# A hybrid attention and retention step on eight cores: values, two modulation blocks and the first scores placed inside the head pipeline

## What was changed

The 12 value groups (`v_group`) are emitted in steps 9 to 23 of the head pipeline, one to a step, and take their banks from `aux_ring`, which shrinks from four banks to three; bank 7 is that of the modulation blocks. Two modulation blocks (4 and 5 of layer 0) are fed one multiplication at a time between those of the projections of the pipeline; every later block moves forward by two places, and layer 0's MLP has ten blocks instead of twelve. The first six score steps are emitted in steps 26 to 31 of the pipeline, on banks 0 to 3, while the pipeline's own items use banks 4 to 7 from step 24 on. The cache and the held-back weight blocks are fetched from step 8 instead of 19. The squares of tile 1 come later, in three steps. Further: the two halves of the last token tile get dependency tokens and an `rsr` buffer of their own at the end (`split_last`); the head-tail pieces at MLP entry begin after the first group instead of the second; three of the eight chunks of the norm of tile 2 are scaled on VectorE instead of one; the copies of the retention states all go to ScalarE.

```diff
@@ -461,6 +461,7 @@
...
                 tiny_q.append(fin)
+                tiny_q.extend([lambda: None] * 12)
             else:
@@ -475,18 +476,30 @@
...
+    half_x = []
+    half_h = []
+
+    def split_last():
+        for k in range(8):
+            for dst, src in ((half_x, b_xT[k][2]), (half_h, b_hT[k][2])):
+                b = Buf(f"half{k}_{len(dst)}")
+                b.w = src.w
+                b.r = list(src.r)
+                dst.append(b)
+
     def tile_norm(l, wn, t, sqv=None, c0=0, w=512):
...
         cs = slice(c0, c0 + w)
-        ru = t + 1
+        ru = 0 if c0 else t + 1
         sqs = {}
+        xbuf = lambda kc: half_x[kc] if c0 else b_xT[kc][t]
...
             def f():
-                sqs[kc] = (hT[:, kc, sl], b_hT[kc][t]) if sqv is None else sqv()
-                act(sqs[kc][0], xT[:, t, kc, cs], AF.Square, [b_xT[kc][t]], [sqs[kc][1]])
+                sqs[kc] = (hT[:, kc, sl], half_h[kc] if c0 else b_hT[kc][t]) if sqv is None else sqv()
+                act(sqs[kc][0], xT[:, t, kc, cs], AF.Square, [xbuf(kc)], [sqs[kc][1]])
             return f
@@ -502,7 +515,7 @@
...
                     g_ = gsT[:, l, wn, kc, n:n + 1]; sh = modT[:, l, wsh * 8 + kc, n:n + 1]
-                    if kc != 3:
+                    if kc not in ((1, 4, 7) if t == 2 else (3,)):
                         act(hT[:, kc, sl], tmr[:, u, :], AF.Identity, [b_tm[u], b_gs[l][wn], b_mod[l][wsh]], [b_hT[kc][t]], bias=sh, scale=g_)
@@ -511,10 +524,10 @@
...
                 for kc in kcs:
-                    x_ = xT[:, t, kc, cs]; xb = b_xT[kc][t]
+                    x_ = xT[:, t, kc, cs]; xb = xbuf(kc)
                     stt(x_, x_, fngt[:, kc:kc + 1], rsr[:, ru, cs], ALU.mult, ALU.mult, [xb, b_rs[ru], b_const], [xb])
                 k0 = kcs[0]
-                S.dma("sp", o_yT[:, t, k0:k0 + 2, cs], xT[:, t, k0:k0 + 2, cs], reads=[b_xT[k][t] for k in kcs], chan=b_xd[t])
+                S.dma("sp", o_yT[:, t, k0:k0 + 2, cs], xT[:, t, k0:k0 + 2, cs], reads=[xbuf(k) for k in kcs], chan=b_xd[t])
             return f
@@ -602,9 +615,9 @@
...
         A["b_ckb"] = S.dma_buf("ckb")
-        A["b_cvb"] = S.dma_buf("cvb")
-        A["P_ring"] = Ring(range(12)); A["qn_ring"] = Ring(range(4)); A["t1_ring"] = Ring([(tmr[:, 0, :], b_tm[0]), (tmr[:, 1, :], b_tm[1]), (A["t1c"], Buf("t1c"))])
-        A["main_ring"] = Ring([0, 1, 2, 3]); A["aux_ring"] = Ring([4, 5, 6, 7])
+        A["b_cvb"] = S.dma_buf("cvb"); A["b_cvc"] = S.dma_buf("cvc"); A["b_V0"] = Buf("V0")
+        A["P_ring"] = Ring(list(range(4, 12)) + list(range(4))); A["qn_ring"] = Ring(range(4)); A["t1_ring"] = Ring([(tmr[:, 0, :], b_tm[0]), (tmr[:, 1, :], b_tm[1]), (A["t1c"], Buf("t1c"))])
+        A["main_ring"] = Ring([0, 1, 2, 3]); A["aux_ring"] = Ring([4, 5, 6])
         A["ntm_ring"] = Ring([(A["scr"][:, i * 512:(i + 1) * 512], A["b_ntm"][i]) for i in range(2)]
@@ -621,8 +634,8 @@
...
         for hh in range(2):
-            S.dma("pool", A["V"][:, 0:4, hh, 0:128], d_cv[:, hh * 128:(hh + 1) * 128].rearrange("(c p) n -> p c n", p=128), writes=[A["b_V"][0]],
-                  chan=A["b_cvb"])
+            S.dma("pool", A["V"][:, 0:4, hh, 0:128], d_cv[:, hh * 128:(hh + 1) * 128].rearrange("(c p) n -> p c n", p=128),
+                  writes=[A["b_V"][0] if hh else A["b_V0"]], chan=A["b_cvb"] if hh else A["b_cvc"])
@@ -640,6 +653,8 @@
...
                            [blk.buf, b_hT[kc][t]], [b_ps[bk]], inc=(kc == 7))
+                        if tiny_q and kc < 7:
+                            tiny_q.pop(0)()
                     u = sq_ring.next()
@@ -697,23 +712,26 @@
...
-    def v_proj(blk):
-        ensure(blk)
-        sv = v8(wsl[:, blk.slot, :])
-        nvst = A["scr"][:, 1024:2048].rearrange("p (j c) -> p j c", j=4)
-        for tc in range(12):
+    def v_group(blk, tc):
+        def f():
+            ensure(blk)
+            sv = v8(wsl[:, blk.slot, :])
+            nvst = maskt[:].rearrange("p a n -> p (a n)")[:, 0:1024].rearrange("p (j c) -> p j c", j=4)
             t = tc // 4
-            bk = bank_ring.next()
+            bk = A["aux_ring"].next()
             for kc in range(8):
...
                    [blk.buf, b_hT[kc][t]], [b_ps[bk]], inc=(kc == 7))
+                if tiny_q and kc < 7:
+                    tiny_q.pop(0)()
             if tc < 8:
-                evac(A["V"][:, 4 + tc, :, 0:128], ps[:, bk, 0:256].rearrange("p (h n) -> p h n", h=2), [b_ps[bk]], [A["b_V"][1 + t]])
-            else:
-                cp("dve", nvst[:, tc - 8, :], ps[:, bk, 0:256], [b_ps[bk]], [A["b_scr"][2], A["b_scr"][3]])
-                cp("act", A["V"][:, 4 + tc, :, 0:128], nvst[:, tc - 8, :].rearrange("p (h n) -> p h n", h=2), [A["b_scr"][2], A["b_scr"][3]], [A["b_V"][3]])
-        if True:
-            S.dma("sp", o_nv.rearrange("(j p) c -> p j c", p=128), nvst, reads=[A["b_scr"][2], A["b_scr"][3]], chan=A["b_scr"][2])
+                cp("dve", A["V"][:, 4 + tc, :, 0:128], ps[:, bk, 0:256].rearrange("p (h n) -> p h n", h=2), [b_ps[bk]], [A["b_V"][1 + t]])
+                return
+            cp("dve", nvst[:, tc - 8, :], ps[:, bk, 0:256], [b_ps[bk]], [b_early[0], b_early[1]])
+            cp("act", A["V"][:, 4 + tc, :, 0:128], nvst[:, tc - 8, :].rearrange("p (h n) -> p h n", h=2), [b_early[0], b_early[1]], [A["b_V"][3]])
+            if tc == 11:
+                S.dma("sp", o_nv.rearrange("(j p) c -> p j c", p=128), nvst, reads=[b_early[0], b_early[1]], chan=A["b_scr"][2])
+        return f
@@ -794,7 +812,7 @@
...
                     mm(ps[:, ob, o0:o0 + 129], A["P24"][:, p0:p0 + 128], A["V"][:, kc, kvh, 0:129], i == 0, i == nk_ - 1,
-                       [vbuf(kc), A["b_V1"], A["b_P24"][2 * u + i % 2]], [b_ps[ob]], inc=(i == nk_ - 1 or x == hi - 1))
+                       [vbuf(kc), A["b_V0"], A["b_V1"], A["b_P24"][2 * u + i % 2]], [b_ps[ob]], inc=(i == nk_ - 1 or x == hi - 1))
                     if tiny_q and x % 4 == 3:
@@ -862,8 +880,8 @@
...
             x_ = xT[:, t, o, c0:c0 + w]
-            stt(x_, ps[:, bk, 0:w], modT[:, l, wg * 8 + o, n:n + 1], x_, ALU.mult, ALU.add,
-                [b_ps[bk], b_mod[l][wg], b_xT[o][t]], [b_xT[o][t]])
+            xb = half_x[o] if c0 else b_xT[o][t]
+            stt(x_, ps[:, bk, 0:w], modT[:, l, wg * 8 + o, n:n + 1], x_, ALU.mult, ALU.add, [b_ps[bk], b_mod[l][wg], xb], [xb])
         return f
@@ -904,7 +922,7 @@
...
                     ev(oc, t, bk)
-                for p_ in mix([lambda oc=oc, t=t: grp(oc, t) for t in range(3) for oc in range(4)], head_tail, 1):
+                for p_ in mix([lambda oc=oc, t=t: grp(oc, t) for t in range(3) for oc in range(4)], head_tail, 0):
                     p_()
@@ -953,6 +971,8 @@
...
         steps.append(drain)
+        if parts:
+            steps.append(split_last)
         out, tail = w2_last()
@@ -1177,7 +1197,7 @@
...
                 sg, sgb = R["stage"].next()
-                cp("dve" if d else "act", sg, ps[:, bk, :], [b_ps[bk]], [sgb])
+                cp("act", sg, ps[:, bk, :], [b_ps[bk]], [sgb])
                 S.dma("sp", o_ns[s_, d, h], sg, reads=[sgb], chan=R["b_ns"][u])
@@ -1417,18 +1437,39 @@
...
         NX[b_ + 4] = [n0_stat(t)]
+        if t == 1:
+            NX[b_] = []
+            NX[b_ + 1] = []
+            NX[b_ + 2] = [n0_sq(t, (0, 1, 2), ("act",))]
+            NX[b_ + 3] = [n0_sq(t, (3, 4, 5), ("act",))]
+            NX[b_ + 4] = [n0_sq(t, (6, 7), ("act",)), n0_stat(t)]
         NX[b_ + 5] = [n0_xr(t, (0, 1, 2), ("dve",)), n0_md(t, (0, 1, 2), True), n0_xr(t, (3, 4, 5), ("dve",)), n0_md(t, (3, 4, 5), True),
                       n0_xr(t, (6, 7), ("dve",)), n0_md(t, (6, 7), True)]
-    NX[19] = [attn_hold_off]
-    for s_, cur in enumerate(pipeline_steps([it[:5] for it in qitems], [0, 1, 2, 3, 4])):
+    def rebank():
+        A["main_ring"].items = [4, 5, 6]
+        A["aux_ring"].items = [7]
+        drain()
+    att, att_last = attention_steps()
+    exq = [mod_blk(0, hb, spread=True) for hb in range(4, 4 + 2)]
+    NX.setdefault(8, []).append(attn_hold_off)
+    for i, s_ in enumerate((9, 10, 11, 12, 14, 15, 16, 18, 20, 21, 22, 23)):
+        NX.setdefault(s_, []).append(v_group(bkv, i))
+    for i, e_ in enumerate(exq):
+        NX.setdefault((12, 21)[i], []).extend([drain, e_])
+    NX.setdefault(23, []).append(rebank)
+    NX.setdefault(24, []).append(lambda: release(bq0))
+    NX.setdefault(25, []).extend(att[0:2])
+    NX.setdefault(28, []).append(lambda: release(bq1))
+    NX.setdefault(30, []).append(lambda: release(bkv))
+    for i in range(6):
+        NX.setdefault(26 + i, []).append(att[2 + i])
+    for s_, cur in enumerate(pipeline_steps([(it[0], it[1], it[2], it[4], it[3]) for it in qitems], [0, 1, 2, 4, 3])):
         steps.extend(cur)
...
             steps.extend(NX[s_])
-    steps.append(lambda: v_proj(bkv))
-    steps.append(lambda: (release(bq0), release(bq1), release(bkv)))
     marks['qkv_done'] = len(steps)
-    att, att_last = attention_steps()
```

(12 more changed lines are left out.)

## What the kernel has to compute

```python
for i in range(DEPTH):                      # DEPTH = 2
    mc = adaln_params(c_ctx[None, :], w_mod[i], b_mod[i])   # silu(c) @ w_mod + b, six parts
    ms = adaln_params(c, w_mod[i], b_mod[i])
    hp = modulate(rms_norm(xp, norm_g[i, 0]), mc[0], mc[1])
    hs = modulate(rms_norm(xs, norm_g[i, 0]), ms[0], ms[1])
    if i % N_MIXERS == 0:
        qp, kp, vp = attn_qkv(hp, attn_w_qkv[j], attn_q_norm[j], attn_k_norm[j], False)
        op = block_attention(qp, kp, vp) @ attn_w_o[j]
        qs, ks_, vs = attn_qkv(hs, attn_w_qkv[j], attn_q_norm[j], attn_k_norm[j], True)   # rotary
        k_all = jnp.concatenate([cache_k[:, j], ks_], axis=1)
        v_all = jnp.concatenate([cache_v[:, j], vs], axis=1)
        os_ = block_attention(qs, k_all, v_all) @ attn_w_o[j]
    else:
        op, sf, sb = retention_mixer(hp, ...)      # chunkwise scans, both directions
        os_, _, _ = retention_mixer(hs, ...)
    xp = xp + mc[2] * op
    xs = xs + ms[2] * os_
    hp = modulate(rms_norm(xp, norm_g[i, 1]), mc[3], mc[4])
    hs = modulate(rms_norm(xs, norm_g[i, 1]), ms[3], ms[4])
    xp = xp + mc[5] * sq_relu_mlp(hp, mlp_w1[i], mlp_w2[i])
    xs = xs + ms[5] * sq_relu_mlp(hs, mlp_w1[i], mlp_w2[i])
y_prompt = rms_norm(xp, final_norm_g); y_sample = rms_norm(xs, final_norm_g)
```

## Baseline

| what | value |
|---|---|
| time, median of 3 runs | 1369.76 us (lowest 1369.71) |
| the profiled execution, its own time | 1370.53 us |
| its span, slowest core (all eight: 1358.6 to 1369.0) | 1369.0 us |
| TensorE (PE) busy | 1238.8 us, 90% |
| VectorE (DVE) busy | 744.7 us, 54% |
| ScalarE (ACT) busy | 553.7 us, 40% |
| GpSimd (POOL) busy | 155.7 us, 11% |
| chain of work that ended last, share of PE | 77% |

### Profiler output for the unedited kernel

How to read it: one execution, slowest core, us unless ns; L and a number is a source line. 1 busy time by engine, 2 the same in 40 slices (tenths; PEclk the granted TensorE clock), 3 DMA queues, 4 the chain that set the end, 5 groups by cost and what they waited for, 6 DMA issues and landing times.

```text
span 1369.0 us, 22039 instructions; the slowest of 8 cores (1358.6 to 1369.0 us)
## 1 busy us (share of the span) xinstructions
PE 1238.8 (90%) x7570; PEld 644.4 (47%) x7570; DVE 744.7 (54%) x1255; ACT 553.7 (40%) x831; POOL 155.7 (11%) x248
## 2 busy tenths in 40 slices
PE   1587789899899999997999989898999999999994
PEld 1232467654344444443455656655434444444443
DVE  3276233346466556663565646464664566655655
ACT  1487589846311221112474545453552111122132
POOL 3154000000000000000004232332000000000000
PEclk9988999999999999998999999999999999999998
DMA  9903513403451355546211222314135233232013
GB/s 180 245 10 58 112 33 74 83 1 78 112 92 32 73 97 108 94 91 105 50 32 30 79 43 66 77 33 89 36 62 106 49 62 55 39 62 48 15 62 123
DMA packets 20700, 99.18 MB, mean 72 GB/s; under 512 B 3184, under 2 KB 6256, under 8 KB 10992
## 3 DMA queue, kind: packets, MB, share of 16 engines
q0 software_dynamic: 11696, 75.01, 30.5%
q1 hardware_dynamic: 8896, 22.77, 4.8%
HBM read 161.24 MB, written 11.53 MB: 126 GB/s over the span
## 4 chain that ended last, share of the span: by engine, by line
PE 77%; DVE 7%; DMA 6%; ACT 5%; issue 4%; POOL 1%; DVEq 0%; ACTq 0%; SPq 0%; POOLq 0%
PE ps L296 76%; ACT arena L307 3%; DMA xT<-xin 2%; DMA wsl<-wqkv 2%; DVE arena L311 1%; ACT hT L307 1%; DVE tmr L311 1%; PE ps L299 1%; DMA nv<-arena 1%; DVE xT L320 1%; DMA wsl<-w 1%; DVE rsr L311 1%; DVE smallt L1225 1%; ACT rsr L307 0%; DVE arena L320 0%
## 5 line engine op out<-in xcount | busy, mean ns | idle before, releaser
L296 PE MATMUL ps<-hT,wsl 128*128 128x512 bf16 x2544 | 587.7, 386 | 25.2 <-ACT hT L307 13.6
L307 ACT ACTIVATE arena<-ps 128x512 f32<-128x512 f32 (+2 forms) x332 | 250.7, 768 | 502.2 <-PE ps L296 487.1
L296 PE MATMUL ps<-arena,wsl 128*128 128x512 bf16 (+1 forms) x1920 | 411.5, 369 | 6.8 <-DMA wsl<-w 5.8
L296 PEld LDWEIGHTS ps<-hT,wsl 128*128 128x128 bf16 x2544 | 249.7, 99 | 328.0 <-issue 54.0
L320 DVE SCALAR_TENSOR_TENSOR xT<-ps,modT,xT 128x512 f32<-128x512 f32 (+1 forms) x392 | 284.7, 738 | 112.8 <-PE ps L296 88.9
L296 PEld LDWEIGHTS ps<-arena,wsl 128*128 128x128 bf16 x1920 | 182.2, 98 | 198.9 <-issue 14.7
L311 DVE TENSOR_TENSOR arena<-arena 128x512 bf16<-128x512 f32 x192 | 132.7, 692 | 218.6 <-ACT arena L307 217.4
L296 PE MATMUL ps<-arena 128*128 128x129 bf16 (+2 forms) x1296 | 143.3, 257 | 19.2 <-DVE hT L326 8.2
L296 PE MATMUL ps<-scT,wsl 128*128 128x2 bf16 x768 | 100.7, 165 | 23.0 <-DMA wsl<-w_mod 18.2
L296 PEld LDWEIGHTS ps<-arena 128*128 128x128 bf16 x1296 | 93.2, 97 | 51.1 <-issue 26.9
L307 ACT ACTIVATE hT<-xT 128x512 bf16<-128x512 f32 (+1 forms) x98 | 56.5, 590 | 102.7 <-DVE xT L320 90.1
(11 more groups left out here) (93 smaller groups left out, 665.4 us busy)
## 6 DMA issues: line engine op xcount, KB each, us to landing
wsl<-w POOLq DMA_DIRECT2D x32, 1024.0 KB, 8.6
wsl<-w_mod POOLq DMA_DIRECT2D x24, 1024.0 KB, 9.3
wsl<-wr POOLq DMA_DIRECT2D x8, 1024.0 KB, 9.3
xT<-xin SPq DMA_DIRECT2D x3, 2048.0 KB, 19.0
yT<-xT SPq DMA_DIRECT2D x8, 512.0 KB, 2.8
wsl<-wqkv POOLq DMA_DIRECT2D x3, 1024.0 KB, 25.3
ns<-rsr SPq DMA_DIRECT2D x11, 256.0 KB, 2.2
wsl<-wo POOLq DMA_DIRECT2D x2, 1024.0 KB, 8.9
```

The lines of the kernel that those rows point to most:

```text
L296: return S.op("pe", lambda: nc.tensor.matmul(out, lhsT, rhs, start=start, stop=stop), r, w, inc)
L307: return S.op("act", lambda: nc.scalar.activation(out=out, in_=in_, func=func, **kw), r, w)
```

## Timing with the edit

New time over old: 0.9817, so faster.

The changed kernel takes 1345.17 us (median; the kernel before, beside it, 1369.71 us). The ratio is 0.9817 with a 95% interval of 0.9803 to 0.9831: 24.5 us or 1.8% faster. The span of the slowest core fell from 1369.0 to 1342.3 us, and every core gained.

The account below looks back on a forecast made before the run. TensorE was taken to set the pace, with gaps in the head. Value groups 8 us, earlier scores about 5, modulation blocks 1.5 and the rest 3 sum to 17.5 us, taking 1369.8 to 1352 us, range 1339 to 1364.

Parts of the forecast that it names:

- the head and the modulation blocks: Head pipeline, start of attention and layer 0's MLP: value groups 8 us, earlier scores about 5, two modulation blocks 1.5.
- the split tokens, the MLP entries and the retention copies: End of the kernel, MLP entries and retention: put at 3 us together, an estimate.
- the prediction's row: Last 29 us of the kernel before: TensorE busy 11.73 us.
- The head's own term: Head: value groups bring 8 us (some 6 of idle filled, about 2 from clock), scores begun earlier about 5.
- The better clock: Value groups in the head: moved to a stretch with a clock nearer to 1.00, giving back about 2 us.
- TensorE's 4.46 us: Between the value projection's end and 173.5 us: one wait of 4.46 us, read as for the first exponentials.
- The strongest rival of the prediction: Head: three auxiliary banks cause waits, ScalarE the true bound, about 1 us more per 34 steps, 1385 us; no separate chance.
- The modulation blocks: Two blocks, 64 multiplications at 0.02 to 0.03 us each, leave the full MLP for the head's gaps: 1.5 us.
- The retention copies: Retention: counted in the 3 us shared with split tokens and MLP entries, no size of their own.

## Afterwards

### Why the prediction was right in its total and wrong in its parts

The prediction gave 1352 us with a range of 1339 to 1364 and faster by 17.5 us; the kernel took 1345.2 us, faster by 24.5 us. Direction and range held, but the total came from parts of which the largest was too large and the smallest far too small: 14.5 us were expected of the head and the modulation blocks, where 9.6 us were measured, and 3 us of all the rest, where 12.6 us were. That the total came within 7 us is in part luck, since the two errors offset each other.

- **About half of the gain is the small waits, and that is the larger part.** The last stage alone, with separate dependency tokens for the two halves of the last tile, gave 7.5 us (1362.48 beside 1370.28 us, ratio 0.9945 with 0.9927 to 0.9962). The two MLP entries alone gave 5.1 us (ratio 0.9963 with 0.9946 to 0.9980). Together that is 12.6 of about 25 us; the work moved into the head and the two modulation blocks brought 9.6 us (7.1 to 12.1). The prediction put "the split tokens, the MLP entries and the retention copies" at 3 us together. That term was never worked out from the end's own rows, and it is the step that failed most.
- **At the end**, the prediction's row showed TensorE busy 11.73 of the last 29 us, and the prediction took nothing out of it but a share of the 3 us. What was in it was a false dependency of the two halves of the last tile: the second half's residual sums waited for the first half's stores, twice 2.3 us, and TensorE waited three times over 3 us, twice behind these and once because the first half's sums stood behind squares of the second half. With the change TensorE is busy 19.22 of the last 29 us.
- **At the MLP entries**, the norm of the last tile begins one group earlier and gives three chunks to VectorE. TensorE's wait at the entry of layer 0 fell only from 2.8 to 1.9 us with this alone. The 27 products behind it took 7.7 to 9.0 us before, by core, and 6.12 us on four of six cores (7.81 us on two) after. Over the 9.0 us the granted clock was 0.67, partly at 1.2 GHz; in the changed kernel, where the wait is 2.2 us, the products that took 6.12 us ran at 1.00, 2.4 GHz. So a wait near 3 us is priced too low by its own length here, and its price is a range: behind the same wait the products took 1.6 to 2.9 us longer than where the clock stayed up, and in the kernel before without the store of the new values the clock stayed up behind it on three of six cores, with 6.01 us. The Trainium skill, "TensorE: Matmul & The Clock Gate", section "Wait — 56ns, not 53.3ns?", has back-to-back products of 512 columns every 426.7 ns at the lower clock and every 215.7 ns at the higher one; the trace agrees for the higher one, with 62 of them in 13.54 us, 218 ns each.
- **The head's own term was too large.** The prediction counted 8 us for value products placed into gaps and a better clock, and 5 us for scores begun earlier. With end, entries and retention copies put back, the rest of the change gave 9.6 us, of which the stretch from the 60th product to the end of attention shows only 2.1 us in the median core. Among the cores that ended last it is more: from the 60th to the 700th product the longest took 144.2 us before and 136.9 us in the changed kernel. The better clock, put at about 2 us, did not come: the time at 1.2 GHz in that stretch went from 32.4 to 30.7 us in the median core, worth under 1 us by an estimate from these two numbers. Two things took the rest.
- **First, a new wait at the end of the head.** The 40 products in which attention begins did come 6.2 us earlier, but the ninth exponential writes into the buffer that the store of the new keys still reads, and ScalarE waited 7.0 us for that store (6.0 us and 1.0 us). Before the change it waited 4.5 us for the store of the new values at the same place, on the slowest core. The prediction read TensorE's 4.46 us there as a wait for exponentials and did not see that ScalarE itself waited for a store. The store lands 12.4 us after its issue because 1 MB weight blocks, two to three at a time, are fetched beside it: with these fetches held until the stores had landed, it took 2.1 us and the kernel 1336.9 us, 8.5 us less than the changed kernel. With the key stores left out it took 1333.6 us. In the median core this takes 5.5 of the 6.6 us that the move is worth when neither kernel has a store in the way.
- **Second, the gaps moved rather than filled.** With no store in the way of either kernel (the values' store left out before, the keys' stores left out or freed of the fetches after), the stretch went from 134.8 to 128.2 us, 6.6 us and not 13. The waits of TensorE from 60 to 165 us, on the slowest core of each, add up to 21.2 us before and 18.0 us after. Before, they were mostly for ScalarE's norm and squares; after, those shrank, and waits for VectorE's part of the rotation and of the norm came in their place. The waits of PE in the kernel before, 60 to 165 us (us in total, times, longest us):

```profile
PE ps L296 <- ACT hT L307: 7.6, 10, 2.4
PE ps L296 <- ACT sqr L307: 5.8, 3, 4.7
PE ps L296 <- ACT arena L307: 4.4, 5, 1.9
PE ps L296 <- DVE arena L320: 3.4, 1, 3.4
```

The same view of the changed kernel:

```profile
PE ps L296 <- DVE tmr L311: 4.2, 5, 1.6
PE ps L296 <- ACT arena L307: 4.2, 3, 2.1
PE ps L296 <- DVE arena L311: 3.5, 1, 3.5
PE ps L296 <- ACT hT L307: 2.8, 5, 1.5
PE ps L296 <- ACT sqr L307: 2.2, 1, 2.2
```

- **The strongest rival of the prediction** was that three auxiliary banks make rotation and value groups wait, about 1 us in each step, for 1385 us. Such waits are there, 4.2 us in five places (the first line of the changed kernel's waits), and they are about an eighth of the 34 us that this rival supposed; ScalarE, its true bound, was busy 17.08 us from 100 to 120 us where it had been 19.00. That the third bank and not VectorE's queue causes them was not tried.
- **The modulation blocks** were put at 1.5 us. The MLP of layer 0, which lost two of them, fell from 260.9 to 257.7 us, 3.2 us. The pace of 0.02 to 0.03 us for each of 64 multiplications explains up to 1.9 us. TensorE's waits for the additions that end a block (`modT`) fell there from 3.3 us in five places to 2.4 us in one, with twelve empty entries put behind each block. Which share is whose was not separated.
- **The retention copies** are worth nothing that can be seen: the retention took 360.3 us before and 360.4 us after.

### What to carry to other kernels

When work is split into halves so that the end pipelines better, give each half its own dependency tokens and its own scratch row, down to the store; otherwise the second half waits for the first half's store and the first half's sums for the second half's squares. Before moving work ahead of a stage, look up which buffer that stage first writes and what still reads it: a store that shares the transfer engines with prefetched weights can be the next bound, and holding the prefetch back for it was worth 8.5 us here. Price a wait of TensorE with the products behind it, in the rows that show the clock, and on several cores. Where the slowest core sets the time, look at what it gains and not at the median core alone.

### What the runs showed of the hardware that was not expected

- A 256 KB store took 12.4 us beside two to three 1 MB fetches that convert to bf16, and 2.1 us without them, nearly six times. In the kernel before, beside the end of one such fetch, it took 3.2 and 3.9 us on the slowest core. The transfer engines were busy 0.99 of the time from 140 to 160 us while they moved 164 GB/s, against 1.00 and 221 GB/s in the opening stretch of the kernel before (40 to 60 us).
- The same wait of TensorE, 2.8 us at the same place, was followed by 27 products in 7.7 to 9.0 us, by core, and in another run of the same entry in 6.01 us on three of six cores; a wait of 2.2 us there by the same products in 6.12 us on four of six cores and in 7.8 us on two.
- Taking away 7.0 us of waits of ScalarE made the kernel 11 us faster, 8.7 us of it from the 60th to the 700th product, where the half-rate time of TensorE fell from 30.7 to 20.5 us at once.
